# One layer step on one core: the output products of the linear attention regrouped, and the scores moved to the head of each attention step

## The chip, the cores and the metric

The kernel runs on one core of a Trainium2 chip. The metric is the device time of one execution in microseconds (us); the verdict is on the median of several executions. TensorE is called PE below, VectorE DVE, ScalarE ACT, GpSimd POOL; the queue that issues most of the loads is SP's.

## What is computed

The reference is one inference step of a trunk with two layers (DEPTH = 2) over 512 latent tokens and 128 context tokens, 640 in all, in float32. Each layer is a modulated norm, one wide input projection, three token mixers side by side, a gated merge, an output projection, and a mixture of experts. Two of the mixers matter here.

Gated linear attention, 4 heads, both directions, in chunks of 64 tokens:

```python
att = jnp.where(causal, jnp.einsum("nbhcd,nbhsd->nbhcs", q_in, k_in), 0.0)
o_intra = jnp.einsum("nbhcs,nbhsv->nbhcv", att, vc)
...
o_inter = jnp.einsum("nbhcd,nbhdv->nbhcv", q_in, s_prev)
o = (o_intra + o_inter).transpose(1, 0, 3, 2, 4).reshape(B, L, H, DV)
```

Windowed attention with 8 query heads in 4 pairs and blocks of 128 tokens; a latent block sees its own block, its neighbours and the cached context:

```python
s_ctx = jnp.einsum("brkgd,bpkd->bkgrp", qn, k_ctx).astype(jnp.float32) * scale
s_loc = jnp.einsum("brkgd,bckd->bkgrc", qn, kn).astype(jnp.float32) * scale
...
p = sink_softmax(jnp.concatenate([s_ctx, s_loc], axis=-1), sink).astype(v.dtype)
```

## The kernel before

Each engine has one program written out by hand; semaphores tie them. All 640 tokens are handled as 5 tiles of 128 (TILES; PT = 4 is the tile of the context tokens). A dense product with a weight unit is `feature` (L1957): 8 chunks of 128 features (4 in the branch products "yA"), each in three passes (a high and a low part of both factors), each in two halves of 320 tokens; all its matrix products are recorded at L1965. POOL splits each unit into its parts (L838, L840) from a ring that SP fills.

**Linear attention.** The loop over the 4 heads (L2161) issues on PE, in order: `gla_scores` (transposes L2085 and score products L2093), dense unit "c", `gla_state_sums` (L2105), dense unit "h", `gla_out` (L2118), then the next head's `gate_logits` (L2072), dense "q", `gla_turn` (transposes of the normed output, L2142), dense "k", "r" and "b". `gla_out` waits for the states (DVE, L1500) and then goes through the five tiles. For each it issues one product of the masked scores with the values, 128 x 128 in and out (L2124), and then the products of the queries with the states, one per chunk and direction (L2134). Their stationary operand has 64 columns, and the result lands in partitions 0 to 63 or 64 to 127. There are 4 of them for a latent tile and 2 for the context tile. The result of a tile accumulates in a quarter of PSUM bank 4 (tiles 0 to 3) or in bank 5 (tile 4). In the trace, a float32 product of two operands is two instructions, and a transpose is one.

On DVE the same head is: convolution `conv_u`, `square_sums` (waits for ACT's squares L1068, which wait for `gla_out`), `gate_bias`, `normed` (L1547, which `gla_turn` waits for), `decay_sums`, `gla_y`, `decayed`, `conv_y`, then `masked_scores` and `states` of the next head.

**Attention.** PE goes through 25 steps (p, b): p is a head pair (0 to 3, and 4 for the tail), b a block (0 to 4). In a step (L2274) it issues, for earlier work, `weigh` (L2246, probabilities times values of the block before, products at L2260 with a stationary operand of 64 columns) and `turn` (L2233, transposes L2243 of block b of pair p-1), then `scores` (L2209, products L2230 of block b of pair p, which contract over 64 partitions, one product for either half of the array), and then a dense unit from the table DENSE (L69), which has none for b = 3. At b = 4 of pairs 0 to 2, `rotate` (L2189, one product of 512 columns, L2197) stands ahead of the scores; it serves the rotary embedding of the pair after the next, whose last DVE instruction is L1589 in `rope`.

What each waits for: `weigh` waits for ACT's copy of the transposes (`probs_copy`, L1144) and, at b = 1, for DVE's `take_y` of the pair before (L1630). `turn` waits for the normalised probabilities. `scores` waits for the previous block's scores to be taken out of PSUM by DVE (L1598), and at b = 0 for `rope`. DVE takes a block's scores out only when both `scores` of this step and `turn` of this step are done, since the scores replace the probabilities that `turn` reads:

```python
def scores(p, b):
    n = (l * PAIRS + p) * TILES + b
    lo_, hi_ = span(b)
    if p:
        dve.wait_ge(s_pt, SET + n - TILES + 1)
    dve.wait_ge(s_sc, SET + n + 1)
```

Of the kernel before, what the change touches and what calls it, by code (L numbers as in the profile page):

```python
# [27 lines left out]
TILES = TOK // P  # L28
PT = TILES - 1
# [3 lines left out]
HEADS, DK, DV, CHUNK = 4, 128, 128, 64  # L33
# [32 lines left out]
PAIRS = AH // KVH  # L66
# [142 lines left out]
def build(nc, a, out_yp, out_ys, out_st, out_ck, out_cv):  # L209
    with ExitStack() as ctx:  # L210
# [16 lines left out]
        def at(name, shape, dt, offset):  # L227
            return nc.alloc_sbuf_tensor_at(name, shape, dt, offset=offset)
# [70 lines left out]
        v_sb = at("v_sb", [P, HEADS, TILES, DV], F32, o_w)  # L299
        cb = at("cb", [P, 2, TOK], F32, o_w + 4 * ROW)  # L300
        En = at("En", [P, 2, TOK], F32, o_w + 6 * ROW)
        asum = at("asum", [P, TILES, P], F32, o_w + 7 * ROW)
# [10 lines left out]
        st = [at("st0", [P, NST, DV], F32, o_yhi + 8 * ROW), at("st1", [P, NST, DV], F32, o_ylo + 8 * ROW)]  # L313
# [110 lines left out]
        ps = ctx.enter_context(nc.psum_tensor("ps", [P, 8, 512], F32))  # L424
# [183 lines left out]
        def hold(eng):  # L608

            eng.sem_inc(s_held[eng.engine])  # L610
# [20 lines left out]
        def score_bank(i, b):  # L631

            return ((0, 1), (1, 4))[b == PT][i]
# [1308 lines left out]
        def _(pe):  # L1942
# [3 lines left out]
            mm = nc.tensor.matmul  # L1946
# [59 lines left out]
            for l in range(DEPTH):  # L2006
# [111 lines left out]
                def gla_out(h):  # L2118
                    hh = l * HEADS + h
                    pe.wait_ge(s_gst, SET + hh * 2 + 2)  # L2120
                    hold(pe)
                    for t in range(TILES):
                        dst = ps[:, 4 + t // 4, (t % 4) * DV:(t % 4 + 1) * DV]
                        mm(dst, asum[:, t, :], v_sb[:, h, t, :], start=True, stop=False, skip_group_check=True)  # L2124
                        for d in range(2):
                            for n in (2 * t, 2 * t + 1):
                                o = CHUNK * (n % 2)
                                if n < SCH:
                                    i = n if d == 0 else SCH - 1 - n
                                elif n == (NCH - 1 if d == 0 else SCH):  # L2130
                                    i = SCH
                                else:
                                    continue
                                ins = mm(dst[o:o + CHUNK, :], cb[:, d, n * CHUNK:(n + 1) * CHUNK], st[d][:, i, :], start=False, stop=(d == 1),  # L2134
                                         skip_group_check=True)
                    ins.then_inc(s_go, 1)

# [17 lines left out]
                for t in range(TILES):  # L2155
                    ins = tr(psf[:, 3072 + t * P:3072 + (t + 1) * P], tvT[:, t * P:(t + 1) * P], ident)
# [32 lines left out]
                def rotate(j):  # L2189
                    pe.wait_ge(s_kraw, SET + l * 5 + j + 1)  # L2190
                    if j:
                        pe.wait_ge(s_rope, SET + l * 5 + j)
                    else:
                        pe.wait_ge(s_gyt, SET + (l + 1) * HEADS)
                    if j > 1:
                        pe.wait_ge(s_sce, SET + (l * PAIRS + j - 2) * TILES + PT)
                    mm(ps[:, 0, :], rot, qraw[:, 0:SAMPLE], start=True, stop=True).then_inc(s_rot, 1)  # L2197
# [11 lines left out]
                def scores(p, b):  # L2209

                    n = (l * PAIRS + p) * TILES + b
                    if b == 0:
                        pe.wait_ge(s_rope, SET + l * 5 + p + 2)
                        pe.wait_ge(s_qc, SET + l * 4 + p + 1)
                        if p == 0:
                            pe.wait_ge(s_kc, SET + l + 1)
                    if b == PT and p >= 2:
                        pe.wait_ge(s_yc, SET + l * PAIRS + p - 1)
                    pe.wait_ge(s_sce, SET + n)
                    own_ = P + b * P  # L2220
                    if b == PT:
                        parts = [(P, own_, P)]
                    elif b == 0:
                        parts = [(P, own_, P), (2 * P, 0, P), (3 * P, own_ + P, P)]
                    else:
                        parts = [(0, own_ - P, 2 * P), (2 * P, 0, P)] + ([(3 * P, own_ + P, P)] if b < PT - 1 else [])
                    for to, from_, m in parts:
                        for i in range(KVH):
                            rows = slice(HD * i, HD * (i + 1))
                            ins = mm(ps[:, score_bank(i, b), to:to + m], qT[rows, p % 2, b * P:(b + 1) * P], kT[rows, from_:from_ + m], start=True, stop=True)  # L2230
                    ins.then_inc(s_sc, 1)

                def turn(p, b):  # L2233

                    n = (l * PAIRS + p) * TILES + b
                    lo_, hi_ = span(b)
                    pe.wait_ge(s_p, SET + n + 1)
                    pe.wait_ge(s_pte, SET + n)
                    if p == 0 and b == 0:
                        pe.wait_ge(s_sigA, SET + l * KC + 1)  # L2240
                    for j in range(ktiles(b)):
                        for i in range(KVH):
                            ins = tr(ps[:, 2 + i, j * P:(j + 1) * P], s_sb[:, i, b, lo_ + j * P:lo_ + (j + 1) * P], ident)  # L2243
                    ins.then_inc(s_pt, 1)

                def weigh(p, b):  # L2246

                    n = (l * PAIRS + p) * TILES + b
                    pe.wait_ge(s_pte, SET + n + 1)
                    if b == 0 and p:  # L2250
                        pe.wait_ge(s_yc, SET + l * PAIRS + p)
                    if b == PT and p + 1 < PAIRS:
                        pe.wait_ge(s_sce, SET + n + TILES + 1)
                    vals = [tv[:, PT, :]] if b == PT else (
                        ([tv[:, b - 1, :]] if b > 0 else []) + [tv[:, b, :], cv[:, :]] + ([tv[:, b + 1, :]] if b < PT - 1 else []))
                    for j, v in enumerate(vals):
                        for i in range(KVH):
                            o = HD * i
                            dst = ps[o:o + HD, 4, 0:P] if b == PT else ps[o:o + HD, 5, b * P:(b + 1) * P]
                            ins = mm(dst, v[:, o:o + HD], pT[:, i, j * P:(j + 1) * P], start=(j == 0), stop=(j == len(vals) - 1))  # L2260
                    if b == PT:
                        ins.then_inc(s_ao, 1)
# [10 lines left out]
                last = ("yA", 0)  # L2273
                for p, b in STEPS:  # L2274
                    q, c = (p - 1, b - 1) if b else (p - 2, PT)
                    if q >= 0:
                        weigh(q, c)
                    if p:
                        turn(p - 1, b)
                    if p < PAIRS:  # L2280
                        if b == PT and p + 1 < PAIRS:
                            rotate(p + 2)
                        scores(p, b)
                    if (p, b) in DENSE:
                        what, n = DENSE[p, b]
                        if last[0] == "Q":
                            pe.wait_ge(s_kraw, SET + l * 5 + last[1] + 2)
                        elif last[0] == "mA":
                            pe.wait_ge(s_sigA, SET + l * KC + last[1] + 1)
                        else:  # L2290
                            pe.wait_ge(s_zA, SET + l * KC + last[1] + 1)
                        {"mA": gate_a, "yA": branch_a, "Q": q_chunk}[what](n)
                        last = what, n
                    if (p, b) in GATE_B:
                        if b == 0:
                            pe.wait_ge(s_sce, SET + (l + 1) * PAIRS * TILES)
                        feature(l, "mB", 0, merge_pair(0, 0), hT, chunks=GATE_B[p, b])
# [103 lines left out]
                for t in range(TILES + 1):  # L2401
                    for i in range(min(t + 1, TILES)):
                        ins = mm(ps[:, 6, t * NE:(t + 1) * NE], tri_b[:, 0:P] if i == t else tri_b[:, P:], Em[:, i, :], start=(i == 0), stop=(i == min(t, TILES - 1)))
# [6 lines left out]
                with pe.Fori(0, now) as r:  # L2410
# [3 lines left out]
                    for e in range(EARLY):  # L2414
                        pe.wait_ge(r_oh, SET + g * 4 + e + 1)
                        for t in range(TILES):
                            ins = mm(ps[:, 4, 2 * e:2 * e + 2], onehot[:, e, t, :], tok_b[:, t, :], start=(t == 0), stop=(t == TILES - 1))
                        ins.then_inc(r_idx, 1)
                    pe.wait_ge(r_oh, SET + g * 4 + 3)
                    for t in range(TILES):  # L2420
                        rows_ = slice(t * NE, (t + 1) * NE)
                        for i, h in enumerate((Hp, Hq)):
                            ins = mm(ps[:, 5, 0:NE * 16], h[:, rows_, :].rearrange("p e h -> p (e h)"), Lm[:, rows_, :].rearrange("p e n -> p (e n)"),
                                     start=(t == 0 and i == 0), stop=(t == TILES - 1 and i == 1))
# [93 lines left out]
```

## Time and profile before

| | |
|---|---|
| median of three runs | 1956.82 us (1960.05, 1952.89, 1956.82) |
| profiled execution | span 1956.0 us; the page shows no time outside the span |
| busy PE, DVE, ACT, POOL | 1770.5, 1094.1, 713.1, 628.9 us |
| linear attention, layer 0 | about 110 to 330 us of the span |
| attention, layer 0 | about 340 to 500 us |
| the same in layer 1 | about 944 us later |

How to read it: PE is busy for nine tenths of the span, but its records overlap (a matrix product's record ends after the next one's has begun), so a busy PE is not one at its peak. What an instruction costs the stream is read from the distance between starts. The timeline merges neighbouring instructions of a line: the first number is the start of the first, the second the time to the end of the last, and x the count.

### The profile page before, as it was taken

How to read it: one execution, taken by the hardware profiler on the slowest of the kernel's cores; microseconds unless marked ns; L12 is line 12 of the kernel's file. 1: busy time of each engine (PE TensorE's matmuls, PEld its weight loads, DVE VectorE, ACT ScalarE, POOL GpSimd, SP SyncE). 2: the span in 40 equal slices, each digit the busy share in tenths (PEclk: the TensorE clock that was granted, in tenths of full speed). 3: DMA queues.
4: the chain of work that ended last, by engine and by line, in shares of the span. 5: the costliest groups of instructions: out<-in, count | busy, mean ns of one | idle time of the engine just before them, and what ended most of it. 6: DMA issues, size and time to landing. Idle time of an engine off the chain costs nothing.

```text
span 1956.0 us, 31552 instructions
## 1 busy us (share of the span) xinstructions
PE 1770.5 (91%) x11747; PEld 1559.7 (80%) x11747; DVE 1094.1 (56%) x1622; ACT 713.1 (36%) x1061; POOL 628.9 (32%) x414
## 2 busy tenths in 40 slices
PE   3999999999999997899689999999999999859990
PEld 1899999888898974677579999998889898647770
DVE  1257785546222236799753777655432332669985
ACT  1333331445100003588643333134430000238872
POOL 2243443322344450111205433332324445111102
PEclk8999999999999998899889999999999999969995
DMA  7428882212355576999753222231225556189974
GB/s 283 103 66 279 286 307 67 74 56 71 105 169 178 164 253 224 351 402 401 293 160 85 60 60 61 62 80 53 63 83 175 165 172 239 57 292 391 402 297 182
DMA packets 260657, 355.65 MB, mean 182 GB/s; under 512 B 45568, under 2 KB 178064, under 8 KB 259504
## 3 DMA queue, kind: packets, MB, share of 16 engines
q1 hardware_dynamic: 231568, 273.58, 42.6%
q10 hardware_dynamic: 21472, 53.04, 7.4%
q0 software_dynamic: 7488, 27.27, 3.7%
q8 instruction: 86, 1.41, 0.3%
q14 instruction: 43, 0.35, 0.1%
HBM read 319.95 MB, written 67.44 MB: 198 GB/s over the span
## 4 chain that ended last, share of the span: by engine, by line
PE 74%; DVE 9%; issue 5%; DMA 4%; ACT 4%; DVEq 2%; POOL 1%; ACTq 1%; POOLq 0%; SPq 0%; PEldq 0%
PE ps L1965 45%; PE ps L2449 6%; PE ps L2045 3%; PE ps L1980 3%; PE ps L2467 2%; DMA raw<-in_w_ada 2%; DVE w_lo L1861 2%; PE ps L1996 2%; PE ps L2230 2%; PE ps L2260 2%; PE ps L2243 2%; DVE xT_lo L1866 1%; PE ps L2031 1%; PE ps L2134 1%; DVE x L1691 1%
## 5 line engine op out<-in xcount | busy, mean ns | idle before, releaser
L838 POOL CAST w_hi<-raw 128x1024 fp32r<-128x1024 f32 (+1 forms) x173 | 169.5, 980 | 809.5 <-PE ps L1965 528.3
L1965 PE MATMUL ps<-hT_hi,w_hi 128*128 128x320 f32 x1728 | 399.8, 312 | 5.2 <-POOL w_lo L840 3.2
L1965 PE MATMUL ps<-hT_hi,w_lo 128*128 128x320 f32 x1728 | 393.3, 308 | 0.0
L1965 PE MATMUL ps<-hT_lo,w_hi 128*128 128x320 f32 x1728 | 393.2, 308 | 0.0
L840 POOL TENSOR_TENSOR w_lo<-raw,w_hi 128x1024 fp32r<-128x1024 f32 (+1 forms) x173 | 373.1, 2157 | 25.0 <-issue 0.2
L1965 PEld LDWEIGHTS ps<-hT_hi,w_hi 128*128 128x128 f32 x1728 | 286.4, 188 | 13.5 <-issue 3.8
L1965 PEld LDWEIGHTS ps<-hT_lo,w_hi 128*128 128x128 f32 x1728 | 288.8, 188 | 0.0
L1965 PEld LDWEIGHTS ps<-hT_hi,w_lo 128*128 128x128 f32 x1728 | 288.7, 188 | 0.0
L871 POOL DMA_INDIRECT xg<-h_scratch,sidx x32 | 50.8, 1588 | 352.0 <-PE ps L2440 216.0
L1185 ACT ACTIVATE sg<-ps 128x640 f32<-128x640 f32 x32 | 22.5, 704 | 337.8 <-PE ps L1965 322.0
L1598 DVE SCALAR_TENSOR_TENSOR s_sb<-ps,con 128x384 f32<-128x384 f32 (+2 forms) x80 | 40.8, 552 | 111.3 <-PE ps L2230 111.3
L1861 DVE TENSOR_TENSOR w_lo<-raw_more,w_hi 128x1024 fp32r<-128x1024 f32 x80 | 96.3, 1221 | 8.2 <-ACT w_hi L1250 7.3
L1668 DVE TENSOR_TENSOR sg<-sg,ps 128x640 f32<-128x640 f32 x16 | 13.1, 822 | 156.0 <-PE ps L1965 156.0
L2449 PE MATMUL ps<-w_hi,xT_hi 128*128 128x512 f32 x192 | 82.3, 429 | 17.6 <-DVE xT_lo L1866 17.6
L1250 ACT CAST w_hi<-raw_more 128x1024 fp32r<-128x1024 f32 x80 | 83.7, 1047 | 28.7 <-PE ps L2449 21.7
L1965 PE MATMUL ps<-yT_hi,w_hi 128*128 128x320 f32 x384 | 92.9, 323 | 0.0
L1965 PE MATMUL ps<-yT_hi,w_lo 128*128 128x320 f32 x384 | 87.4, 308 | 0.0
L1965 PE MATMUL ps<-yT_lo,w_hi 128*128 128x320 f32 x384 | 87.3, 308 | 0.0
L1965 PEld LDWEIGHTS ps<-yT_hi,w_hi 128*128 128x128 f32 x384 | 62.6, 188 | 30.0 <-ACT sg L1185 25.0
L1136 ACT ACTIVATE s_sb<-s_sb,small 128x384 f32<-128x384 f32 (+2 forms) x80 | 48.7, 609 | 87.9 <-DVE small L1606 87.9
L2449 PE MATMUL ps<-w_hi,xT_lo 128*128 128x512 f32 x192 | 78.2, 407 | 0.0
L2449 PE MATMUL ps<-w_lo,xT_hi 128*128 128x512 f32 x192 | 78.1, 407 | 0.0
(341 smaller groups left out, 3287.1 us busy)
## 6 DMA issues: line engine op xcount, KB each, us to landing
raw<-in_w_in SPq DMA_DIRECT2D x104, 512.0 KB, 4.6
raw<-in_w_ada SPq DMA_DIRECT2D x90, 512.0 KB, 6.8
expert_scratch<-in_zeros SPq DMA_DIRECT2D x16, 2048.0 KB, 11.5
raw<-in_w_exp_down SPq DMA_DIRECT2D x36, 512.0 KB, 11.6
raw_more<-in_w_exp_gate SPq DMA_DIRECT2D x68, 256.0 KB, 8.2
raw_more<-in_w_exp_up SPq DMA_DIRECT2D x68, 256.0 KB, 10.7
expert_scratch<-yo ACTq DMA_DIRECT2D x32, 512.0 KB, 6.5
raw<-in_w_exp_gate SPq DMA_DIRECT2D x60, 256.0 KB, 8.6
```

Source lines behind the costliest of these rows:

```text
L838: nc.gpsimd.tensor_copy(hi[:, 0:n], raw[:, slot, 0:n])
L840: nc.gpsimd.tensor_tensor(lo[:, 0:n], raw[:, slot, 0:n], hi[:, 0:n].bitcast(F32), ALU.subtract).then_inc(s_split, 1)
L871: nc.gpsimd.indirect_dma_start(out=xg[:, e % 2, :], out_offset=None, in_=h2_d, in_offset=bass.IndirectOffsetOnAxis(ap=sidx[:, e:e + 1].bit ...
L1136: A(s_sb[:, i, b, lo_:hi_], s_sb[:, i, b, lo_:hi_], ACT.Exp, bias=a_nm[:, j:j + 1], accum_out=a_rs[:, j:j + 1])
L1250: nc.scalar.copy(ex_hi(j), raw_slot(ex_slot(j))).then_inc(r_hi, 1)
L1598: ins = V.scalar_tensor_tensor(s_sb[:, i, b, lo_:hi_], ps[:, score_bank(i, b), lo_:hi_], float(HD) ** -0.5, strip[:, lo_:hi_], ALU.mult, A ...
L1861: V.tensor_tensor(ex_lo(j), raw_slot(ex_slot(j)), ex_hi(j).bitcast(F32), ALU.subtract).then_inc(r_lo, 1)
L1965: ins = mm(ps[0:m, 2 * b + c, 0:HT], w[:, k * m:(k + 1) * m], act_pair[h][:, chunk0 + k, HT * c:HT * (c + 1)], start=(k == 0 and i == 0), ...
L1980: ins = mm(ps[:, bank(t), :], act_pair[h][:, k, t * P:(t + 1) * P], w[:, cols], start=(k == 0 and i == 0), stop=(k == KC - 1 and i == 2))
L1996: ins = mm(ps[32 * c:32 * c + 2, ada_bank(l, p), :], condT[:, k, :], rows_, start=(k == 0), stop=(k == KC - 1))
L2045: ins = mm(ps[:, t % PT, :], hT[h][:, 2 * j + kk, t * P:(t + 1) * P], w[:, 512 * kk:512 * kk + 512], start=(j == 0 and kk == 0 and q == 0) ...
L2449: ins = mm(ps[:, 4 + e % 2, :].rearrange("p (i f) -> p i f", i=2), (xT_hi, xT_lo)[h][:, e % 2, k, :], w.rearrange("p (i k f) -> p i k f", ...
```

## The change

Two orders are changed on PE; no instruction is added, removed or resized, and no wait is added.

```diff
 def gla_out(h):
     hold(pe)
+    def out_of(t):
+        return ps[:, 4 + t // 4, (t % 4) * DV:(t % 4 + 1) * DV]
     for t in range(TILES):
-        dst = ps[:, 4 + t // 4, (t % 4) * DV:(t % 4 + 1) * DV]
-        mm(dst, asum[:, t, :], v_sb[:, h, t, :], start=True, stop=False, skip_group_check=True)
+        mm(out_of(t), asum[:, t, :], v_sb[:, h, t, :], start=(t % 4 == 0), stop=False, skip_group_check=True)
+    for t in range(TILES):
         for d in range(2):
             for n in (2 * t, 2 * t + 1):
...
-                ins = mm(dst[o:o + CHUNK, :], cb[:, d, n * CHUNK:(n + 1) * CHUNK], st[d][:, i, :], start=False, stop=(d == 1),
+                ins = mm(out_of(t)[o:o + CHUNK, :], cb[:, d, n * CHUNK:(n + 1) * CHUNK], st[d][:, i, :], start=False, stop=(d == 1),
```

In `gla_out` the five products of the masked scores come first, then all 18 products with the states. Only the first product into each bank now carries the start flag, since several results are open in one bank at once.

```diff
 for p, b in STEPS:
     q, c = (p - 1, b - 1) if b else (p - 2, PT)
+    if p < PAIRS:
+        scores(p, b)
     if q >= 0:
         weigh(q, c)
     if p:
         turn(p - 1, b)
-    if p < PAIRS:
-        if b == PT and p + 1 < PAIRS:
-            rotate(p + 2)
-        scores(p, b)
+    if b == PT and p + 1 < PAIRS:
+        rotate(p + 2)
     if (p, b) in DENSE:
```

In a step the order weigh, turn, (rotate,) scores, dense becomes scores, weigh, turn, (rotate,) dense.

## Rows read from the trace of the kernel before

**Rows 1.** The page: busy time of the engines, and the group of ACT's exponentials

```profile
PE 1770.5 (91%) x11747; PEld 1559.7 (80%) x11747; DVE 1094.1 (56%) x1622; ACT 713.1 (36%) x1061; POOL 628.9 (32%) x414
...
L1136 ACT ACTIVATE s_sb<-s_sb,small 128x384 f32<-128x384 f32 (+2 forms) x80 | 48.7, 609 | 87.9 <-DVE small L1606 87.9
```

**Rows 2.** Windows, linear attention of layer 0: PE, PEld, DVE, ACT, POOL, clock, DMA

```profile
110.00:330.00 220.00, 219.17 (x1666) 209.43 (x1665) 154.91 (x225) 69.94 (x93) 86.60 (x49) 1.00 0.65 214
```

**Rows 3.** Timeline of PE, `gla_out` of head 0, layer 0: start, length, instruction, count

```profile
142.72 0.38 PE L2124 MATMUL ps<-v_sb,asum 128*128 128x128 f32 x2
143.03 0.66 PE L2134 MATMUL ps<-st,cb 128*64 128x128 f32 x8
143.62 0.49 PE L2124 MATMUL ps<-v_sb,asum 128*128 128x128 f32 x2
144.04 0.66 PE L2134 MATMUL ps<-st,cb 128*64 128x128 f32 x8
144.63 0.49 PE L2124 MATMUL ps<-v_sb,asum 128*128 128x128 f32 x2
...
147.43 1.34 PE L2072 MATMUL ps<-lrT,w_gate 16*128 16x320 f32 x8
```

**Rows 4.** Timeline of PE, full-width products and transposes in a row, head 0

```profile
123.23 1.28 PE L2093 MATMUL ps<-cb,En 128*128 128x128 f32 x10
124.35 0.71 PE L2085 MATMUL ps<-con,sp__93 128*128 128x128 f32 x5
...
155.85 0.71 PE L2142 MATMUL ps<-con,yb 128*128 128x128 f32 x5
...
156.70 0.45 PE L1965 MATMUL ps<-hT_lo,w_hi 128*128 128x320 f32 x2
```

**Rows 5.** Timeline, heads 0 and 3 of layer 0: normed output on DVE, transposes on PE

```profile
152.41 0.86 DVE L1547 TENSOR_SCALAR yb<-ps,small 128x128 f32<-128x128 f32 x3
...
316.40 1.39 DVE L1547 TENSOR_SCALAR yb<-ps,small 128x128 f32<-128x128 f32 x5 [1.92 <-ACT small L1072]
...
319.09 0.71 PE L2142 MATMUL ps<-con,yb 128*128 128x128 f32 x5
```

**Rows 6.** Timeline of PE, attention step (1, 2) of layer 0

```profile
393.71 0.45 PE L1965 MATMUL ps<-hT_hi,w_lo 128*128 128x320 f32 x2
394.10 0.66 PE L2260 MATMUL ps<-pT,tv 128*64 128x128 f32 x8
...
395.12 1.09 PE L2243 MATMUL ps<-con,s_sb 128*128 128x128 f32 x8
...
397.62 0.45 PE L1965 MATMUL ps<-hT_lo,w_hi 128*128 128x320 f32 x2
```

**Rows 7.** Timeline of PE, attention step (0, 4) of layer 0

```profile
370.03 1.10 PE L2197 MATMUL ps<-qraw,con 128*128 128x512 f32 x2 [1.38 <-DVE s_sb L1598]
...
371.88 0.46 PE L1965 MATMUL ps<-hT_lo,w_hi 128*128 128x320 f32 x2
```

**Rows 8.** Timeline of PE and DVE, attention steps (1, 3) and (1, 4) of layer 0

```profile
404.07 0.45 PE L1965 MATMUL ps<-hT_hi,w_lo 128*128 128x320 f32 x2
...
406.29 0.92 PE L2230 MATMUL ps<-kT,qT 64*128 64x256 f32 x8
407.24 0.66 PE L2260 MATMUL ps<-pT,tv 128*64 128x128 f32 x8
407.33 1.02 DVE L1598 SCALAR_TENSOR_TENSOR s_sb<-ps,con 128x384 f32<-128x384 f32 x2 [5.81 <-PE ps L2230]
408.50 1.10 PE L2197 MATMUL ps<-qraw,con 128*128 128x512 f32 x2
...
410.35 0.45 PE L1965 MATMUL ps<-yT_lo,w_hi 128*128 128x320 f32 x2
```

**Rows 9.** Timeline of PE, the waits in attention steps (2, 0) and (3, 1)

```profile
416.76 0.94 PE L2230 MATMUL ps<-kT,qT 64*128 64x128 f32 x12 [1.85 <-DVE qT L1589]
...
461.87 0.44 PE L2260 MATMUL ps<-pT,tv 128*64 128x128 f32 x4 [1.48 <-DVE yT_lo L1630]
```

## Prediction, made before the changed kernel ran

> **What bounds the kernel now.** I read the page first: PE is busy 91% of the span, no other engine over 56% [rows 1]. The windows by stage come next: in the linear attention PE is busy 219.2 of 220 us at a granted clock of 1.00, DVE only 154.9 [rows 2]. So in the stretch that the first edit touches, time taken from PE's stream is time taken from the kernel, as long as DVE and ACT stay ahead. Then I read PE's timeline for the distances between starts, since its records overlap. What the reader is to see there is a pause wherever PE changes between full-width work and work in halves of the array.
>
> **The price of a switch.** Ten full-width instructions in a row take 1.12 us, 0.11 each, and so do transposes mixed with them [rows 4]. Instructions of half width run in pairs. In `gla_out` a tile takes 144.63 - 143.62 = 1.01 us [rows 3]. It has two full-width instructions and four pairs, six slots of 0.109 or 0.65 us. The other 0.35 us are its two switches, one into the halves and one back. In attention step (1, 2), from the last dense pair before to the second dense pair after is 3.91 us [rows 6]. Its parts at their own pace are: two dense pairs 0.59 (0.147 an instruction), weigh 8 slots 0.87, transposes 8 slots 0.87, scores two 256-column slots at 0.215 and four of 0.109, 0.87. That is 3.20 and leaves 0.71 for four switches. A switch so costs about 0.15 (with weigh) to 0.20 us (with scores). Between transposes and dense work there is none: the second dense pair starts 156.70 - 155.85 = 0.85 us after the first of five transposes, which is 5 x 0.109 + 2 x 0.147 [rows 4].
>
> **Edit 1, linear attention.** Before, a head has five switches into the halves and four back. Afterwards it has one switch in. Four times 0.35 is 1.40 us per head; the head's 4.71 us (142.72 to 147.43) [rows 3] become 3.3. Eight heads in two layers give 11.2 us. All 18 state products still come in pairs of lower and upper half, also across tiles. The wait ahead of it is unchanged, and no other queue is touched: PE issues no DMA here.
> Who would stop PE when it comes 1.4 us earlier? The next wait on it is `gla_turn`. DVE's path to it hangs on the convolution, not on `gla_out`, so it does not come earlier. In head 3 the normed output is done at 316.40 + 1.39 = 317.79 and PE comes at 319.09 [rows 5]: 1.30 us of cover, for 1.40 us and some 0.1 us of signal. That loses 0.2 us in each layer. In head 0 DVE is done at 153.27 [rows 5] and PE comes at 155.85 [rows 4], 2.6 us later, and heads 1 and 2 run alike, which covers it. Sum: -11.2 + 0.4 = -10.8 us.
>
> **Edit 2, attention, steps with dense work on both sides.** Weigh, turn, scores, dense has four switches; scores, weigh, turn, dense has three, since turn to dense is none. At 0.71 for four, two of 0.20 drop (turn to scores, scores to dense) and dense to scores (0.20) takes the place of dense to weigh (0.14). The new one, scores straight to weigh, the trace shows only with a wait in it: 406.29 to 407.24 is 0.95 us where two slots of 0.215 and two of 0.109 need 0.65 [rows 8], and I put some 0.10 of the 0.30 left to the wait for ACT's copy. The bounds are 0 and 0.30; I take 0.15, as at the other switches of weigh (1.02 us for eight slots of 0.109 [rows 6]). Gain: 0.2 us in each of (1,1), (1,2), (2,1), (2,2), (3,0), (3,2), 1.2 us a layer. (1, 0) has no weigh and stays equal.
> The Trainium skill, page "TensorEngine Tiling (Array Packing)", section Key Properties, says that changing the tiling mode, not just the tile, drains the engine. By that rule scores to weigh, row halves to column halves, can't be the free end of my bounds, which would make the sum 4.2 us smaller still (28 places); the value taken agrees with it, and no row shows that switch alone.
>
> **Step (0, 4)**: the wait of 1.38 us for DVE stays [rows 7], but scores now follow scores and rotate leads into dense work. From the wait's end to the second dense pair: 1.85 us before; then 2 slots 0.22, a switch 0.20, rotate 2 x 0.43, two dense pairs 0.29: 1.57. Gain 0.3.
>
> **The double steps (p, 3) and (p, 4)**, with no dense work between, are where the order costs. Scores of (p, 4) wait until DVE has taken out those of (p, 3), and DVE may do that only after turn. Before, weigh, turn and rotate lay in between. Now nothing does. For p = 1 [rows 8]: scores start at 404.07 + 0.39 = 404.46 (the distance from dense to weigh in rows 6), weigh 0.85 later at 405.31, turn another 1.02 later at 406.33. Its record ends at 407.2 (six transposes), DVE starts its take-over 0.12 later, as it does behind the scores now (407.21 to 407.33), needs 1.02, and PE restarts 0.15 behind (408.35 to 408.50): 408.49. Then scores 0.42, weigh 0.80, turn 0.27, rotate 0.86, two dense pairs 0.29: 411.13 against 410.35, **+0.8**. Pair 2 is the same. Pair 3 has no rotate and so saves a switch less: **+1.0**.
> **Step (2, 0)** already waits 1.85 us for `rope` [rows 9], whose chain on DVE begins with the take-over and keeps its place in time. Weigh and turn were done inside this wait; now they come behind it. Weigh costs 0.37 (two slots and a switch), turn 0.80 (six and a switch), less the 0.20 from scores to dense: +1.0, which contains the +0.8 of p = 1.
> **Step (3, 1)** waits 1.48 us ahead of weigh for DVE's `take_y` [rows 9]. The scores (0.87 and a switch, 1.07) now run inside that wait, and a switch is saved: -1.3.
> ACT's copy now starts 0.9 us later in a step, behind the scores. It costs nothing, because ACT waits for DVE's maximum ahead of each of the 40 blocks' exponentials, 87.9 us in all or 2.2 each [rows 1], and 0.9 fits in that. Were that cover gone, the exponentials are late next, and behind them the normalisation, which turn needs only a whole pair later.
> Sum for a layer: -0.3 - 1.2 - 1.3 + 1.0 + 0.8 + 1.0 = 0.0. **Edit 2 gives nothing.**
>
> **Total**: 1956.0 - 10.8 = 1945.2 us of span; the median of the runs is 0.8 longer than that profiled span, so 1946.0. What follows both stages (merge, projection, experts) starts from PE's or DVE's end and so moves along. About 0.3% (5.9 us) is what a measurement of this kernel can tell from no change.
>
> **Rivals.**
> A. *The pause is a weight load, not a switch.* Each masked-score product would then pay its 0.42 us (143.62 to 144.04) also among its like, and only the state products gain: 5 x 0.42 + 18 x 0.109 + 0.25 = 4.3 us a head, 0.4 less, 3.2 in all: 1954, no change. The ten full-width instructions in 1.12 us speak against it [rows 4]. 4%. It is what the Trainium skill gives, "TensorE: Matmul & The Clock Gate", The mechanism in Part 3: weight loads overlap running products only where the row group differs.
> B. *DVE paces the head loop.* Then edit 1 gives nothing and the time stays at 1956.8. For it: DVE gains nothing from the edit, and head 3 has only 1.30 us [rows 5]. Against: 2.6 us in the others. 5%.
> C. *The double steps grow*, the slower side. If DVE comes to the take-over late by x, six places cost x each. At these places it is 0.12 us behind PE now [rows 8]. The gain of 10.8 us is eaten at x = 1.8 us, and over 2.8 us the kernel is slower by 0.3%, some 1963 us. ACT's later copy is the way to it. 3%.
> D. *Attention is worse by a few us*, with scores to weigh at 0.30 (28 x 0.15 = 4.2 us) or `rope` late also at (1, 0) and (3, 0), which wait for nothing now: +4 to +5, so 1951. 8%, half of it inside 0.3%.
> My forecast has 80%.
>
> **Range.** Scores to weigh comes 28 times: free, it would give 4.2 us (1941.8), and at 0.30 it costs as much (1950.2). Single runs lie 3.6 us around their median, so a median can be off by 2. With D that makes 1940.5 to 1952.5. Faster 0.84 (the forecast and half of D), same 0.13 (A, B, the rest of D), slower 0.03 (C).
>
> **What would show it.** The changed profile should have per head 10 instructions of L2124, then 36 of L2134, and 3.3 us from the first to what follows; a wait of 0.2 us ahead of L2142 in head 3 only; in step (1, 2) 3.7 us from pair to pair; a wait of about 1.3 us for DVE L1598 ahead of the scores of (1,4), (2,4), (3,4); the wait at (3, 1) down to about 0.7 us. Wrong would be: asum products 0.42 apart (A), waits ahead of L2142 or L2085 in all heads (B), waits for L1598 of over 2 us (C), scores to weigh at 0.30 us over their pace (D).

## The result, and the profile after

| | before | changed |
|---|---|---|
| median | 1954.86 us (4 runs, 1951.93 to 1960.05) | 1943.22 us (4 runs, 1938.99 to 1945.98) |
| profiled execution, span | 1956.0 us | 1942.9 us |
| granted clock, mean of the span | 0.956 | 0.957 |

The ratio is 0.9938, with a 95% interval of 0.9921 to 0.9954: the changed kernel is faster by 0.62%, some 12 us. The forecast was 10.8.

The page of the changed kernel, busy time:

```profile
PE 1754.1 (90%) x11747; PEld 1557.2 (80%) x11747; DVE 1090.7 (56%) x1622; ACT 713.2 (37%) x1061; POOL 624.9 (32%) x414
```

The instruction counts are those of before [rows 1], and PE's busy time is 16.4 us less. Now PE's timeline of `gla_out` in head 0 and of `gla_turn` in head 3 (start, length, instruction, count, then in brackets idle time and its releaser):

```profile
143.18 1.28 PE L2128 MATMUL ps<-v_sb,asum 128*128 128x128 f32 x10
144.38 2.19 PE L2139 MATMUL ps<-st,cb 128*64 128x128 f32 x36
146.50 1.35 PE L2072 MATMUL ps<-lrT,w_gate 16*128 16x320 f32 x8
...
313.69 0.45 PE L1965 MATMUL ps<-hT_hi,w_lo 128*128 128x320 f32 x2
314.12 0.77 PE L2147 MATMUL ps<-con,yb 128*128 128x128 f32 x5
```

The ten pieces of before [rows 3] are two. They take 146.50 - 143.18 = 3.32 us where the same products took 4.71. Ten masked-score instructions pass in 1.20 us, the first switch included. In head 3 the transposes start 0.43 us after the last dense pair instead of 0.29: that is the short wait for the normed output.

PE's timeline in the attention steps (0, 4), (1, 2), (1, 3) with (1, 4), (2, 0) and (3, 1), in that order:

```profile
365.02 0.49 PE L2235 MATMUL ps<-kT,qT 64*128 64x128 f32 x4 [1.29 <-DVE s_sb L1598]
365.45 1.12 PE L2202 MATMUL ps<-qraw,con 128*128 128x512 f32 x2
...
366.70 0.46 PE L1965 MATMUL ps<-hT_lo,w_hi 128*128 128x320 f32 x2
...
388.29 0.46 PE L1965 MATMUL ps<-hT_hi,w_lo 128*128 128x320 f32 x2
...
388.68 1.15 PE L2235 MATMUL ps<-kT,qT 64*128 64x256 f32 x12
389.75 0.66 PE L2265 MATMUL ps<-pT,tv 128*64 128x128 f32 x8
...
390.78 1.09 PE L2248 MATMUL ps<-con,s_sb 128*128 128x128 f32 x8
...
392.01 0.46 PE L1965 MATMUL ps<-hT_lo,w_hi 128*128 128x320 f32 x2
...
398.84 0.93 PE L2235 MATMUL ps<-kT,qT 64*128 64x256 f32 x8
...
400.72 0.87 PE L2248 MATMUL ps<-con,s_sb 128*128 128x128 f32 x6
402.71 0.49 PE L2235 MATMUL ps<-kT,qT 64*128 64x128 f32 x4 [1.11 <-DVE s_sb L1598]
...
410.11 0.94 PE L2235 MATMUL ps<-kT,qT 64*128 64x128 f32 x12 [1.34 <-DVE qT L1589]
...
456.47 0.44 PE L2265 MATMUL ps<-pT,tv 128*64 128x128 f32 x4 [0.52 <-DVE yT_lo L1630]
```

Step (1, 2) takes 392.01 - 388.29 = 3.72 us from a dense pair to the second dense pair behind it, against 3.91 [rows 6]. Scores now wait for DVE's take-over in the double step, 1.11 us, where before nothing waited [rows 8]. The wait at (3, 1) fell from 1.48 to 0.52 us. The wait at (2, 0) did not stay, as I had assumed: it is 1.34 us where it was 1.85 [rows 9].

Both traces laid over each other, dense block by dense block, give the shift of each step, in us (layer 1 in brackets where it differs). The forecast's +1.0 at (2, 0) contained the +0.8 of the double step ahead of it, so the table lists +0.8 and +0.2:

| part | forecast | measured |
|---|---|---|
| a head, eight times | -1.40 | -1.385 |
| wait in head 3 | +0.2 | +0.19 (+0.22) |
| (0, 4) | -0.3 | -0.26 |
| ordinary steps, six in each layer | -0.2 | -0.19 to -0.20 |
| (1, 3) and (1, 4) | +0.8 | +0.64 |
| (2, 0), beyond that | +0.2 | **-0.70 (-0.44)** |
| (2, 3) and (2, 4) | +0.8 | +0.74 |
| (3, 1) | -1.3 | -1.15 |
| (3, 3) and (3, 4) | +1.0 | +0.90 |
| attention, a layer | 0.0 | **-1.05 (-0.79)** |
| outside both stages (start, experts, merge) | 0 | -0.5 |

The heads give -11.1 us, their waits +0.4, attention -1.8, and the rest some -0.5, which makes the 13.1 us between the two spans. The rest is scatter of loads: it was +0.46 at the start and -0.68 between the layers here, and +1.5 to +2.4 at the start in two experiments that change nothing there.

### The profile page after: what moved, and what is told of

It is laid out like the page before. It is cut to its first block, busy times and chain, and to the rows that moved or that the text cites. A ratio compares the mean times of both kernels' runs of the same rounds, so it can differ in the third digit from the quotient of the medians.

```text
span 1942.9 us, 31552 instructions
## 1 busy us (share of the span) xinstructions
PE 1754.1 (90%) x11747; PEld 1557.2 (80%) x11747; DVE 1090.7 (56%) x1622; ACT 713.2 (37%) x1061; POOL 624.9 (32%) x414
## 3 DMA queue, kind: packets, MB, share of 16 engines
q8 instruction: 86, 1.41, 0.3%
## 4 chain that ended last, share of the span: by engine, by line
PE 74%; DVE 9%; issue 5%; DMA 4%; ACT 4%; DVEq 2%; POOL 1%; ACTq 1%; POOLq 0%; SPq 0%; PEldq 0%
PE ps L1965 46%; PE ps L2454 6%; PE ps L2045 3%; PE ps L1980 3%; PE ps L2472 2%; DMA raw<-in_w_ada 2%; DVE w_lo L1861 2%; PE ps L1996 2%; PE ps L2248 2%; PE ps L2235 2%; PE ps L2265 2%; DVE xT_lo L1866 1%; PE ps L2031 1%; DVE x L1691 1%; PE ps L2105 1%
## 5 line engine op out<-in xcount | busy, mean ns | idle before, releaser
L838 POOL CAST w_hi<-raw 128x1024 fp32r<-128x1024 f32 (+1 forms) x173 | 168.7, 975 | 799.2 <-PE ps L1965 500.0
L1668 DVE TENSOR_TENSOR sg<-sg,ps 128x640 f32<-128x640 f32 x16 | 13.1, 822 | 155.6 <-PE ps L1965 155.6
L1861 DVE TENSOR_TENSOR w_lo<-raw,w_hi 128x1024 fp32r<-128x1024 f32 x64 | 76.0, 1221 | 4.3 <-ACT w_hi L1250 4.0
```

Of the source, the lines that this page charges most:

```text
L838: nc.gpsimd.tensor_copy(hi[:, 0:n], raw[:, slot, 0:n])
L1861: V.tensor_tensor(ex_lo(j), raw_slot(ex_slot(j)), ex_hi(j).bitcast(F32), ALU.subtract).then_inc(r_lo, 1)
```

## The experiments

**The two edits, each alone.** The first kernel is the changed one with the old order in the attention step, the second the one before with the new order there:

```diff
# e1_gla_only, from the changed kernel       # e2_att_only does the reverse
-                    if p < PAIRS:
-                        scores(p, b)
...
-                    if b == PT and p + 1 < PAIRS:
-                        rotate(p + 2)
+                    if p < PAIRS:
+                        if b == PT and p + 1 < PAIRS:
+                            rotate(p + 2)
+                        scores(p, b)
```

> The change in the linear attention alone, attention steps in the old order. Theory (a switch between full-width work and work in halves of the array costs PE 0.15 to 0.20 us): the output products of a head take 3.32 us instead of 4.71, eight heads give 11.1 us, 0.4 is lost ahead of the transposes of head 3, so 10.7 us faster than before (ratio 0.9945), and no change inside the attention steps, with the waits of 1.38, 1.85 and 1.48 us at (0,4), (2,0), (3,1) as before. Rival (the gain needs both edits, because a shift of the weight stream in attention gives part of it): less than 9 us here.

> The change in the attention steps alone. Theory: 0.2 us gained in each ordinary step, 0.6 to 0.9 lost in each double step, 1.15 gained at (3,1), and about 0.7 and 0.4 at (2,0) where the rotary add on DVE escapes POOL's splitting; net 1.05 us in layer 0 and 0.8 in layer 1, so 1.8 us faster (ratio 0.999, not to be told from 1 by the times; read from the trace). Rival (my blind sum): 0.0. Rival 2 (the order matters only behind the shorter head loop): 0.

Edit 1 alone: ratio 0.9963 [0.995, 0.9975], some 7 us. That misses the expected 10.7 us (0.9945) and lies where the rival had it, under 9 us. The rival's cause is not in the trace: the heads again give -1.385 us each and lose 0.19 and 0.22 us in head 3, and no attention step but (2, 0) of layer 0 has moved. Edit 2 alone: 0.9995 [0.9983, 1.0007], and its steps repeat those of the table within 0.02 us. So by the traces the gain is that of the linear attention, and the attention gives about 1 us a layer, which a median can't tell from nothing. The product of the two ratios, 0.9958, is 0.002 short of both edits together, which the three intervals would cover. Most of it is also in the trace of edit 1 alone. Window in layer 0 (span, busy time of PE, PEld, DVE, ACT, POOL with counts, granted clock, DMA share, GB/s):

```profile
415.00:420.00 5.00, 5.00 (x25) 5.00 (x25) 4.45 (x12) 2.74 (x7) 0.00 (x0) 0.66 0.26 93
```

Behind the wait at (2, 0) the granted clock falls to its lower level of 1.2 GHz (0.5) for 3.4 us, and the step is 1.53 us longer. The same follows a wait in the merge of layer 1 (+1.47). Neither is in the trace of before, of the changed kernel or of edit 2 alone. That makes 3.0 of the some 4 us. This one execution also started 2.4 us later, ahead of anything that the edit touches.

**What is the pause in `gla_out`?** The order of before, tile by tile with all its accumulations, but the masked-score product cut into its two halves of 64 columns:

```diff
-                        mm(dst, asum[:, t, :], v_sb[:, h, t, :], start=True, stop=False, skip_group_check=True)
+                        for o in (0, CHUNK):
+                            mm(dst[o:o + CHUNK, :], asum[:, t, o:o + CHUNK], v_sb[:, h, t, :], start=True, stop=False, skip_group_check=True)
```

> The kernel before with nothing regrouped: tile by tile as before, but each full product of the masked scores is cut into two products with 64 columns of stationary operand each, for partitions 0 to 63 and 64 to 127. Ten more products in the program, none of full width between the state products. Theory (the pause is the change of tiling mode): the pauses go, a head's output takes 28 slots of 0.109, one switch in and one out, 3.3 us, as in the changed kernel, so 10.7 us faster than before. Rival 1 (the pause comes when a product adds onto a result just written, or from alternating destinations): the pauses stay, 4.7 us a head, no gain. Rival 2 (weights load only while products of another row group run): more loads, so 5 us or more a head, slower than before by 2 us or more.

PE's timeline, head 0:

```profile
144.27 0.44 PE L2125 MATMUL ps<-v_sb,asum 128*64 128x128 f32 x4
144.54 0.61 PE L2135 MATMUL ps<-st,cb 128*64 128x128 f32 x8
144.98 0.39 PE L2125 MATMUL ps<-v_sb,asum 128*64 128x128 f32 x4
145.20 0.61 PE L2135 MATMUL ps<-st,cb 128*64 128x128 f32 x8
...
147.48 1.35 PE L2072 MATMUL ps<-lrT,w_gate 16*128 16x320 f32 x8
```

With ten instructions more and nothing regrouped, `gla_out` takes 3.21 us. A tile takes 145.20 - 144.54 = 0.66 us, 12 half-width instructions or six slots of 0.109, where it took 1.01. The pauses are gone, so they belonged neither to the accumulation nor to the bank, which are as before. The weight loads did change, a load of 128 columns having become two of 64. Against a weight load as the cause speaks the changed kernel: there ten full-width instructions pass in 1.20 us with a new operand for each product. What is left is the change between full width and halves. Measured from dense block to dense block a head gains 1.41 us, against 1.385 by regrouping; the switch into the halves has only moved ahead of its first instruction. The ratio is 0.9959 [0.9946, 0.9972], 8 us where 10.7 were expected. Two drops of the clock are in its trace, 1.5 us each, at (2, 0) of layer 0 and in the merge of layer 1.

**Old order only where the new one costs.**

```diff
# e4_late; in e5_late_not20 the last term is left out
+                    late = p > 0 and b >= 3 or (p, b) == (2, 0)
-                    if p < PAIRS:
+                    if p < PAIRS and not late:
                         scores(p, b)
...
+                    if p < PAIRS and late:
+                        scores(p, b)
                     if (p, b) in DENSE:
```

> The changed kernel, with the old order (weigh, turn, rotate, scores) kept in the double steps (b = 3 and 4) of pairs 1 to 3 and in step (2,0); scores first everywhere else. Theory: what the new order loses there (0.64 + 0.74 + 0.90 a layer) comes back, what it gains at (2,0) (0.70 and 0.44) goes, so about 1.6 us a layer, 3.1 us faster than the changed kernel (ratio to before 0.992), and the waits ahead of the scores of (1,4), (2,4), (3,4) are gone. The wait of 1.85 us ahead of (2,0) is back, with the rotary add of DVE (L1589) at 1.75 us again. Rival (the double steps wait for something else than DVE's take-over, so the order there does not matter): same time as the changed kernel.

> As the variant with the old order in the double steps, but with scores first also at (2,0). This puts the step (2,0) where my blind sum had it: rope's add on DVE at 1.75 us beside POOL's splitting, and weigh and turn behind the wait. Theory (the sum was right for (2,0), and the changed kernel escaped it only because its slower double step moved POOL's work off the add): PE waits some 2.4 to 3.1 us ahead of the scores of (2,0), L1589 takes 1.75 us, and the dense unit of (2,0) starts 1.0 us later than in the late variant in both layers, and more where the clock falls to 1.2 GHz behind so long a wait (1.5 us each). So 2 to 5 us slower than the late variant, about the time of the changed kernel (0.993 to 0.995 of before). Rival (scores first at (2,0) is free or a gain, as the changed kernel's trace has it): L1589 about 0.8 to 1.1 us and no loss there against the late variant.

e4_late: 0.992 [0.9904, 0.9937]. Against the changed kernel the double steps give back 0.64, 0.73 and 0.90 us, as the table has them. The dense unit of step (2, 0) starts 1.06 us later, some 0.35 of it by a slower clock, so the step costs 0.7 us (0.43 in layer 1), as expected. Its wait is 1.85 us again. PE's timeline, and the window:

```profile
412.11 0.99 PE L2235 MATMUL ps<-kT,qT 64*128 64x128 f32 x12 [1.85 <-DVE qT L1589]
```

```profile
410.00:415.00 5.00, 3.15 (x22) 2.73 (x21) 4.41 (x6) 0.80 (x1) 1.37 (x2) 0.79 0.18 52
```

The clock falls here too, +1.15 us more within the dense unit and 1.5 in all, and once more in the merge of layer 1, +1.49. These two drops leave the profiled execution only 0.4 us shorter than that of the changed kernel (1942.5 against 1942.9 us), and the intervals of the two ratios overlap; that e4_late is the faster kernel is read from the steps. e5_late_not20 is the case that my forecast had of (2, 0), `rope` in its old place and the scores first: 0.9942 [0.9924, 0.996], against 0.992 for e4_late. Its wait is 3.02 us:

```profile
411.45 0.94 PE L2235 MATMUL ps<-kT,qT 64*128 64x128 f32 x12 [3.02 <-DVE qT L1589]
```

Against e4_late the step is 0.62 us later in layer 0, where e4_late has already lost some 0.35 to its slower clock, so 0.97; in layer 1 it is 2.53, of which 1.5 is a drop of the clock. With a late rope add the +1.0 of the forecast is right.

**Why the rope add came earlier.** Timelines of POOL and DVE, before:

```profile
414.90 1.26 POOL L840 TENSOR_TENSOR w_lo<-raw,w_hi 128x512 fp32r<-128x512 f32 x1
...
414.96 1.75 DVE L1589 TENSOR_TENSOR qT<-rt,rt 128x512 f32<-128x512 f32 x1
```

and after the change:

```profile
409.65 1.53 POOL L840 TENSOR_TENSOR w_lo<-raw,w_hi 128x512 fp32r<-128x512 f32 x1
...
409.26 0.79 DVE L1589 TENSOR_TENSOR qT<-rt,rt 128x512 f32<-128x512 f32 x1
```

The same addition takes 1.75 us when POOL's subtraction has started 0.06 us before it, and 0.79 when it starts 0.39 us ahead of POOL. POOL is released by the end of PE's dense unit of (1, 4), and this end now comes 0.64 us later, by the slower double step; DVE's chain does not depend on it. In layer 1 the add took 1.79 us before and 1.10 after: it escaped the subtraction there, but not the cast ahead of it. To test it, a copy of 512 columns on DVE ahead of that rope delays the add:

```diff
+                    if j == 3:
+                        V.tensor_copy(rt1[:, :], cossin[:, 0, :])
+                        dve.drain()
```

> The changed kernel with one more DVE instruction of 512 columns (a copy that is overwritten) ahead of the three of rope for pair 3, whose last one, L1589, is what the scores of (2,0) wait for. It takes 0.3 to 0.7 us by itself. Theory (L1589 is stretched when POOL's splitting L840 runs beside it; in the changed kernel it starts 0.4 us ahead of it and escapes): the add now falls under L840 and takes 1.5 us or more instead of 0.79 and 1.10, so the scores of (2,0) come later by the copy and another 0.5 to 0.8 us, 1.0 to 1.5 us a layer in all. Rival (the add was short for another reason): later by the copy alone, 0.3 to 0.7 us.

Timelines of POOL and DVE, layer 0 and layer 1 (the add is L1592 here):

```profile
411.06 1.26 POOL L840 TENSOR_TENSOR w_lo<-raw,w_hi 128x512 fp32r<-128x512 f32 x1
...
411.12 1.75 DVE L1592 TENSOR_TENSOR qT<-rt,rt 128x512 f32<-128x512 f32 x1
...
1351.89 1.63 POOL L840 TENSOR_TENSOR w_lo<-raw,w_hi 128x512 fp32r<-128x512 f32 x1
...
1351.70 0.69 DVE L1592 TENSOR_TENSOR qT<-rt,rt 128x512 f32<-128x512 f32 x1
```

In layer 0 the delayed add starts just behind POOL and takes 1.75 us; the wait ahead of the scores is 2.81 us, 1.47 more for a copy of 0.43, as expected. In layer 1 the expectation failed: POOL started 0.19 us behind the add, the add took 0.69, and the step grew by 0.10 only. Both layers agree with the cause, since the order of the two starts decides; the delay was too short to turn it in layer 1. The clock fell behind the wait of layer 0: the step grew by 3.02 us, some 1.5 of them by the clock. The ratio is 0.995 [0.9932, 0.9967].

**The wait of the merge stage.** Both modulation groups of a merge step are put behind its first unit, so that POOL would have time for its split:

```diff
-                    ada_quad(l, *merge_quad(n, 1))
...
+                    ada_quad(l, *merge_quad(n, 1))
```

The first line stood behind the unit mC, the second stands behind mB, and the order of the loads (L103) follows.

> The changed kernel with one more regrouping of the same kind, in the merge stage: the two groups of four products of the modulation (L1996, stationary operand of 2 columns) that stand behind the units mB and mC of each of the 8 rounds stand together behind mB. Their loads are moved together in SP's queue too. Theory: a group costs 0.09 us going in and 0.20 coming out beside its own pace, so 16 groups fewer on their own give 4.6 us, ratio to before 0.9915. Rival (four 512 KB loads in a row make the next weight units late): waits for POOL L840 or DMA ahead of L1965 in the merge stage, and no gain or a loss.

The rival won: 1.0147 [1.0126, 1.0168], 1985.57 us. The trace's waits of PE and POOL between 560 and 720 us (line waited for, us in total, times, longest):

```profile
PE ps L1966 <- POOL w_lo L841: 10.9, 3, 4.8
...
POOL w_hi L839 <- DMA raw<-in_w_branch: 45.0, 6, 19.7
```

and in the changed kernel, the same stretch:

```profile
POOL w_hi L838 <- DMA raw<-in_w_branch: 52.4, 10, 6.8
```

The denser group of modulation loads stands ahead of the units' weights in SP's queue. POOL's waits for the branch loads sum to no more than in the changed kernel, but the longest is 19.7 us instead of 6.8. PE then waits for POOL 10.9 us in this stretch, where the changed kernel has 1.2 us. The stage's mean granted clock is 0.95 instead of 1.00 there. That the queue's order makes the load late is the reading of these rows; the order on PE and that of the loads were not changed apart.

**Taking the wait at (2, 0) out.** From e4_late, DVE does the rope ahead of the normalisation of the block before:

```diff
# e9_rope_first
                         scores(p, b)
+                    if b == PT and p + 1 < PAIRS:
+                        rope(p + 2, qT[:, (p + 1) % 2, 0:SAMPLE])
                     if s and STEPS[s - 1][0] < PAIRS:
                         normalise(*STEPS[s - 1])
-                    if b == PT and p + 1 < PAIRS:
-                        rope(p + 2, qT[:, (p + 1) % 2, 0:SAMPLE])
```

> The late variant (old order in the double steps and at (2,0)), and DVE does rope at block 4 ahead of the normalisation of block 3, which nobody needs before the next pair. Theory: rope ends 1.3 us earlier and its add escapes POOL's splitting, another 1.0, so the waits of 1.85 and 1.58 us ahead of the scores of (2,0) go; with them goes the drop of the clock to 1.2 GHz that the late variant shows behind the first of them (1.5 us). 3.4 us faster than the late variant, 5 with the clock: ratio to before 0.990. Rival (the wait moves to another place, to take_y or to the exponentials on ACT): under 1.5 us gained.

The rival won: 0.9935 [0.9916, 0.9954], no gain over e4_late. The wait has moved one place on, to the dense unit behind, which waits for DVE to take the branch product out of PSUM, now the last in DVE's queue (the clock falls behind this wait too):

```profile
413.37 0.53 PE L1965 MATMUL ps<-hT_hi,w_hi 128*128 128x320 f32 x2 [1.99 <-DVE ztA L1636]
```

So the branch product goes ahead of the normalisation as well, and a last kernel adds the halves of e3_halves:

```diff
# e11_rope_branch, from e9_rope_first; e12_all has e3_halves' gla_out too
                         rope(p + 2, qT[:, (p + 1) % 2, 0:SAMPLE])
+                        if what == "yA":
+                            branch_a(n)
                     if s and STEPS[s - 1][0] < PAIRS:
                         normalise(*STEPS[s - 1])
...
-                    if what == "yA":
+                    if what == "yA" and not (b == PT and p + 1 < PAIRS):
                         branch_a(n)
```

> The scores stand last in the double steps and in (2,0) as in e4_late, and VectorE does the rope, then the take-over of the branch product (L1636) and only then the normalisation of the step before. Theory (the 1.85 us ahead of (2,0) and the 1.99 us that e9_rope_first had ahead of the dense unit are one chain on VectorE: rope add and branch product, each ahead of the normalisation that nobody waits for yet): the rope add ends about 409.8 on this clock, the branch product about 410.8, before PE has gone through the 0.9 us of transposes and the 1.0 us of scores from 409.6 on; no wait over 0.4 us at (2,0) in either layer and no granted clock of 0.5 behind it. Against e4_late that is -1.85 and -1.58 us of waits and -1.1 to -1.5 us for the clock: a ratio of 0.989 to 0.991, a span of 1936 to 1939 us. Rival (the wait moves once more, to ScalarE's probabilities or to the scores of (2,1), which then come behind the delayed normalisation): a wait of over 1 us elsewhere between 409 and 425, ratio 0.992 to 0.994.

> e11_rope_branch with the masked-score product of the linear attention cut into its two 64-column halves, tile by tile, as in e3_halves. Theory: 3.21 us per head in place of 3.32 (8 heads, -0.9 us), the rest as e11_rope_branch: a ratio 0.0005 below that of e11_rope_branch and the lowest of all runs, 0.988 to 0.9905. Rival (the end of the heads is set by a wait that takes the 0.11 us back, or a change of phase brings the drop of the granted clock back at (2,0)): the same as e11_rope_branch or up to 1.5 us slower.

e11_rope_branch: **0.9897 [0.9883, 0.9912]**, 1937.16 us against 1957.08, a span of 1935.3. Timelines of DVE, POOL and PE:

```profile
408.01 0.69 DVE L1589 TENSOR_TENSOR qT<-rt,rt 128x512 f32<-128x512 f32 x1
408.62 0.82 DVE L1636 TENSOR_TENSOR ztA<-sgA,ps 128x640 f32<-128x640 f32 x1
409.35 1.26 DVE L1612 TENSOR_TENSOR small<-small 128x2 f32<-128x2 f32 x1
...
409.32 1.28 POOL L840 TENSOR_TENSOR w_lo<-raw,w_hi 128x512 fp32r<-128x512 f32 x1
...
408.22 0.87 PE L2250 MATMUL ps<-con,s_sb 128*128 128x128 f32 x6
409.02 0.94 PE L2237 MATMUL ps<-kT,qT 64*128 64x128 f32 x12
409.89 0.56 PE L1967 MATMUL ps<-hT_hi,w_hi 128*128 128x320 f32 x2
```

PE goes through transposes, scores and dense unit without a wait, and the clock stays at 1.00. DVE starts a small instruction right behind POOL's subtraction again, and two columns take 1.26 us instead of 0.16; nobody waits for it. Step (2, 0) is 1.22 us shorter than in the changed kernel, in both layers, and 3.43 us shorter than in e4_late in layer 0, some 1.5 of them by the clock. Of the 7.6 us between the spans of this kernel and the changed one, 4.6 are the old order in the double steps and 2.4 are step (2, 0). The merge of layer 1 has no drop of the clock either, which the edit did not aim at.

e12_all: 0.99 [0.9886, 0.9913], the same as e11_rope_branch. Its expected 0.9 us fails by my own reading of e3_halves: 3.21 against 3.32 us was measured from the first instruction of `gla_out`, and the switch is ahead of it now. From dense block to dense block the heads of both kernels agree to 0.05 us. Of the two, e11_rope_branch is the better, being the simpler: 20 us faster than the kernel before, 8 more than the changed one.

## Why the prediction was right, and where a term was off

**Edit 1.** The price of a pair of switches, 0.35 us from [rows 3], times four, times eight heads, was right to 1%: -1.385 a head against -1.40, and 0.19 and 0.22 us of wait in head 3. Rival A (a weight load) fell: the masked-score products among their like take 1.20 / 5 = 0.24 us each, the first switch included, not 0.42, and the pauses went with the switches both when the order changed and, in e3_halves, when only the width did. The Trainium skill's rule on weight loads, in "TensorE: Matmul & The Clock Gate" (The mechanism in Part 3), from which A came, does not decide the pace here: full-width instructions follow each other in 0.11 us with no change of row group. Its rule on switches, in "TensorEngine Tiling (Array Packing)" (Key Properties), agrees with both. Rival B (DVE paces the heads) fell with the wait: there is one in head 3, and none in the others.

**Edit 2, ordinary steps.** Three switches in place of four give 0.2 us, as forecast. Scores to weigh costs 389.75 - 388.68 - 0.87 = 0.20 us where I took 0.15 between 0 and 0.30. The sum of the step held because single prices erred both ways: dense to scores costs 388.68 - 388.29 - 0.29 = 0.10, where I had 0.20, and from turn to the second dense pair there are 392.01 - 390.78 - 0.87 - 0.29 = 0.07 us, where I had none. In the step of before the scores start at

```profile
396.14 1.15 PE L2230 MATMUL ps<-kT,qT 64*128 64x256 f32 x12
```

so with [rows 6] turn to scores cost 396.14 - 395.12 - 0.87 = 0.15 and scores to dense 397.62 - 396.14 - 0.87 - 0.29 = 0.32, where I had 0.20 each. That these errors cancel is luck; the four switches together were measured, their shares were not. Rival D's 0.30 did not come.

**The double steps.** A new wait of 1.11 to 1.21 us for DVE's take-over, forecast at about 1.3, and +0.64, +0.74 and +0.90 for +0.8, +0.8 and +1.0. Rival C needed a take-over 1.8 us late; it came within 0.2 us of the working. e4_late shows the other side: with the old order there the same amounts come back.

**The step that failed** is (2, 0), "whose chain on DVE begins with the take-over and keeps its place in time". The chain kept its place, but its last member, the rope add, did not keep its length: 0.79 us for 1.75, because the +0.64 just ahead moved POOL's subtraction behind it. With the double step ahead of it the place came to 0.64 - 0.70 = -0.06 us in layer 0 and +0.20 in layer 1 instead of +1.0. That is 1.06 and 0.80 us off, of which the add's length makes 0.96 and 0.69, and it is nearly the whole of attention's -1.05 and -0.79 against 0.0. I had read the length of the add from one place and taken it for a property of the instruction, though 512 columns took DVE 0.68 us two lines earlier. e5_late_not20 and layer 0 of e6_delay show the other case: with the add at 1.75 us the wait is 2.8 to 3.0 us, and in e5_late_not20 my +1.0 holds.

The median came 2.8 us below the 1946.0 forecast. Of that, 2.0 us are the kernel before, whose median went from 1956.82 to 1954.86 with a fourth run. Between the two profiled spans the gain is 13.1 us against 10.8: 1.8 of the difference is attention, and 0.5 is in no step of the change.

## What to carry to other kernels

Group TensorE's instructions by the part of the array they use, or give the odd one the shape of its neighbours: the pair of switches cost 0.35 us here, and the cut into halves was worth as much as the new order. Ahead of a place with a wait, look at how long the releasing instruction takes at other places; if it is longer here, another engine shares something with it, and the cure may be the order of the queue that releases. And put in an engine's queue first what another engine waits for: moving one of two such pieces only moved the wait, moving both took it away.

## What the runs showed of the hardware that I had not expected

**The granted clock falls behind some short waits.** PE's timeline of e3_halves in the merge of layer 1, and its window:

```profile
1541.83 0.54 PE L1965 MATMUL ps<-hT_hi,w_hi 128*128 128x320 f32 x2 [1.83 <-POOL w_lo L840]
1542.20 0.46 PE L1965 MATMUL ps<-hT_lo,w_hi 128*128 128x320 f32 x2
...
1543.31 0.73 PE L1965 MATMUL ps<-hT_lo,w_hi 128*128 128x320 f32 x2
1543.85 0.73 PE L1965 MATMUL ps<-hT_hi,w_lo 128*128 128x320 f32 x2
```

```profile
1540.00:1545.00 5.00, 3.17 (x15) 3.21 (x16) 2.17 (x2) 0.00 (x0) 2.51 (x3) 0.78 1.17 268
```

A dense pair goes from 0.29 to 0.53 us, for 3.4 us at a granted clock of 0.5, which costs about 1.5 us. It came behind waits of 1.8 to 2.8 us in seven of the ten experiments (in e7_quads behind longer ones too). But the kernel before has the same waits (1.85 us at (2, 0), 1.87 in the merge), the changed one waits 1.87 and e12_all 1.85 us in the merge, and their traces show no drop there. PE's timeline of the kernel before in the merge of layer 1, and its window:

```profile
1553.70 0.53 PE L1965 MATMUL ps<-hT_hi,w_hi 128*128 128x320 f32 x2 [1.87 <-POOL w_lo L840]
```

```profile
1550.00:1560.00 10.00, 8.13 (x56) 7.89 (x55) 2.21 (x2) 0.00 (x0) 7.71 (x6) 1.00 0.91 253
```

The 3.02 us of e5_late_not20 in layer 0 have none either; that kernel's window:

```profile
410.00:415.00 5.00, 3.55 (x33) 3.26 (x34) 3.43 (x5) 0.80 (x1) 0.85 (x1) 1.00 0.18 52
```

So the length of the wait alone does not tell. What does stays open; no run aimed at it. Each kernel has only one trace, and the mean clock already differs between executions of one kernel (0.954 to 0.959 in e1_gla_only), so it is not shown either that a drop belongs to the kernel and not to the one execution. It means that removing a wait of some 1.8 us may give up to 3.3, and that the gains of two edits need not add.

**Of DVE and POOL the one that starts second pays.** The add of 0.69 us takes 1.75 when POOL's subtraction started 0.06 us before it, and ends 0.55 us after POOL. When the add was first, it took 0.69 or 0.79 us, and the subtraction 1.63 or 1.53 in place of 1.26. A DVE instruction of 0.16 us became 1.26 and ended with POOL. The Trainium skill has this as a rule, in "SBUF — State Buffer", Who interferes with whom: a VectorE instruction with two inputs in SBUF contends with a GpSimd instruction that reads SBUF, and whichever issues first keeps the other out until it is done. These rows agree with it to some 0.14 us: full blocking would have the add behind POOL end 1.20 + 0.69 = 1.89 us after its start, and it took 1.75. What the rule does not tell, and what I had not asked, is that a shift of 0.64 us in a third engine can turn the order round. The 1.10 us of the add in layer 1 of the changed kernel fits too: there POOL's cast (L838, 0.61 us) started 0.05 us ahead of it, and the add ended 0.54 us behind the cast.
